# First norm of a two-block model: input loads, square sums and synchronisation rearranged

### What is the reference?

```python
def rmsnorm(x, g):
    x32 = x.astype(jnp.float32)
    y = x32 * lax.rsqrt(jnp.mean(x32 * x32, axis=-1, keepdims=True) + EPS)
    return (y * g.astype(jnp.float32)).astype(x.dtype)

h = jnp.concatenate([meta, x], axis=1)      # 272 x 2048
hn = rmsnorm(h, norm_mix[0])
z = hn @ ab_w_in                            # 2048 x 5120, the first projection
...
```

### What does the change do?

The input comes in two column halves, and the transposes of the first eight tiles wait for the first half alone. SyncE, not ScalarE, issues the parameter loads, behind its first four weight parts. VectorE makes all copies to `h`, ScalarE squares each tile as it comes, and TensorE adds the squares of tile k-4 between the transposes; the last four follow. The first three weight splits are placed among these steps, the third within the norm. The parameter transposes and the copies to `vec` stand behind the sums. The meeting "setup" is gone; single semaphores take its place, and the small constants of later stages are made behind the norm.

```diff
@@ -255,10 +255,10 @@
     met = sem("met")
     params_in, masks_made = sem("params_in"), sem("masks_made")
     rows_turned = sem("rows_turned")
-    x_turned, x_kept = sem("x_turned"), [sem(f"x_kept{b}") for b in range(2)]
+    x_turned, x_kept = sem("x_turned"), sem("x_kept")
 
     norm_sq, norm_hi, norm_lo = ({n: sem(f"norm_{what}{n}") for n in which}
-                                 for what, which in (("sq", (0, 4, 5)), ("hi", (0, 1, 2, 3, 5)), ("lo", (0, 1, 2, 3, 5))))
+                                 for what, which in (("sq", (4, 5)), ("hi", (0, 1, 2, 3, 5)), ("lo", (0, 1, 2, 3, 5))))
     norm_sum, norm_std, norm_xn = sem("norm_sum"), sem("norm_std"), sem("norm_xn")
     hid_tap, hid_silu, hid_made = sem("hid_tap"), sem("hid_silu"), sem("hid_made")
     hid_hi_made, hid_lo_made = sem("hid_hi_made"), sem("hid_lo_made")
@@ -289,16 +289,18 @@
 
         eng.sem_inc(passed, 1)
 
-    MEETINGS = order("setup", "ab_out", "ffn0", "cd_out", "ffn1",
+    MEETINGS = order("ab_out", "ffn0", "cd_out", "ffn1",
                      "out")
 
 
-    def load_phase(sp, p):
+    def load_phase(sp, p, between=None):
         n = len(p.parts)
 
         def body(i):
             for v, (u, k0, kt) in enumerate(p.parts):
                 j, w, src = p.base + v, p.jobs[u][1], p.jobs[u][2]
+                if between is not None and v == RING:
+                    between(sp)
                 sp.wait_ge(split, i * n + (j + 1))
                 settle(sp)
                 sp.dma_start(raw[:, j % RING, 0:kt, 0:w], src(i)[:, k0:k0 + kt, :]).then_inc(loaded[j % RING], 16)
@@ -2310,7 +2312,7 @@
     d_row = arena[0:1, 8000:8016]
     stage_out = view(arena, 6144, TOKT, D)
     d_turned, start_v, a_exp = sem("d_turned"), sem("start_vector"), sem("a_exp")
-    input_in = sem("input_in")
+    input_in = [sem(f"input_in{half}") for half in range(2)]
     PARAM_DMAS = 3 + sum((VOFF[name] + n - 1) // P - VOFF[name] // P + 1 for name, n in VECTORS)
 
     def flat_rows(ap):
@@ -2319,11 +2321,15 @@
         return flat.rearrange("(k p) -> k p", p=P)
 
     def start_loads(act):
-        def load(dst, src, arrived=params_in):
-            act.dma_start(dst, src).then_inc(arrived, 16)
-        load(meta_in, a["meta"], input_in)
-        for j in range(TOKT):
-            load(x_in[:, j], a["x"][0, j * P:(j + 1) * P, :], input_in)
+        act.dma_start(meta_in, a["meta"]).then_inc(input_in[0], 16)
+        for half in range(2):
+            c = slice(D // 2 * half, D // 2 * (half + 1))
+            for j in range(TOKT):
+                act.dma_start(x_in[:, j, c], a["x"][0, j * P:(j + 1) * P, c]).then_inc(input_in[half], 16)
+
+    def load_params(sp):
+        def load(dst, src):
+            sp.dma_start(dst, src).then_inc(params_in, 16)
         for name, n in VECTORS:
             src, first, r = flat_rows(a[name]), VOFF[name], 0
             while r < n:
@@ -2335,39 +2341,74 @@
         load(small[:, 1:2], a["ssd_a_log_2"].rearrange("a n -> n a"))
         load(d_row, a["ssd_d_2"])
 
+    x_sq = view(arena, 13600, DK, T)
+    x_squared, vec_made = sem("x_squared"), sem("vec_made")
+
     def start_tensor(pe):
         pe.wait_ge(masks_made, 1)
-        pe.wait_ge(input_in, 16 * (1 + TOKT))
+
+        def square_sum(k):
+            pe.wait_ge(x_squared, k + 1)
+            return nc.tensor.matmul(ps[:, 3, 0:T], ones[:], x_sq[:, k], start=(k == 0), stop=(k == DK - 1))
         for k in range(DK):
+            if k % (DK // 2) == 0:
+                pe.wait_ge(input_in[2 * k // DK], 16 * (TOKT + (k == 0)))
             if k >= 4:
-                pe.wait_ge(x_kept[k % 2], (k - 4) // 2 + 1)
+                pe.wait_ge(x_kept, k - 3)
+                square_sum(k - 4)
             c = slice(k * P, (k + 1) * P)
             nc.tensor.transpose(ps[:, 4 + k % 4, 0:META], meta_in[:, c], ident[0:META, 0:META])
             for j in range(TOKT):
                 mm = nc.tensor.transpose(ps[:, 4 + k % 4, META + j * P:META + (j + 1) * P], x_in[:, j, c], ident[:])
             mm.then_inc(x_turned, 1)
+        for k in range(DK - 4, DK):
+            mm = square_sum(k)
+        mm.then_inc(norm_sum, 1)
         pe.wait_ge(params_in, 16 * PARAM_DMAS)
         for g in range(ROW_GROUPS):
             n = min(P, NROWS - g * P)
             mm = nc.tensor.transpose(ps[:, g // 4, (g % 4) * P:(g % 4) * P + n], rows_in[0:n, g], ident[0:n, 0:n])
         mm.then_inc(rows_turned, 1)
-        nc.tensor.matmul(ps[:, 3, 0:16], ones[0:1, :], d_row, start=True, stop=True).then_inc(d_turned, 1)
+        nc.tensor.matmul(ps[:, 6, 0:16], ones[0:1, :], d_row, start=True, stop=True).then_inc(d_turned, 1)
+
+    START_SPLITS = {8: 0, 12: 1}
 
     def start_vector(dve):
-        for k in range(0, DK, 2):
+        for k in range(DK):
             dve.wait_ge(x_turned, k + 1)
-            nc.vector.tensor_copy(h[:, k], ps[:, 4 + k % 4, 0:T]).then_inc(x_kept[0], 1)
-        for v in range(AHEAD):
-            split_part(dve, ph["ab"], 0, v, PART)
+            nc.vector.tensor_copy(h[:, k], ps[:, 4 + k % 4, 0:T]).then_inc(x_kept, 1)
+            if k in START_SPLITS:
+                split_part(dve, ph["ab"], 0, START_SPLITS[k], PART)
+        dve.wait_ge(norm_std, 1)
+        nc.vector.reciprocal(ps[:, 3, 0:T], ps[:, 3, 0:T])
         dve.wait_ge(rows_turned, 1)
         for b in range((ROW_GROUPS + 3) // 4):
             n = min(512, NROWS - b * 512)
-            nc.vector.tensor_copy(vec[:, b * 512:b * 512 + n], ps[:, b, 0:n])
+            mm = nc.vector.tensor_copy(vec[:, b * 512:b * 512 + n], ps[:, b, 0:n])
+        mm.then_inc(vec_made, 1)
         dve.drain()
+
+        def low(g):
+            t = slice(4 * g, 4 * g + 4)
+            dve.wait_ge(norm_hi[0], g + 1)
+            nc.vector.tensor_tensor(x_lo[:, t, 0:T], xn[:, t], x_hi[:, t, 0:T].bitcast(F32), ALU.subtract).then_inc(norm_lo[0], 1)
+        for g in range(4):
+            for k in range(4 * g, 4 * g + 4):
+                mm = nc.vector.scalar_tensor_tensor(out=xn[:, k], in0=h[:, k], scalar=col("norm_mix", k), in1=ps[:, 3, 0:T],
+                                                    op0=ALU.mult, op1=ALU.mult)
+            mm.then_inc(norm_xn, 1)
+            if g:
+                low(g - 1)
+            if g == 1:
+                split_part(dve, ph["ab"], 0, 2, PART)
+        dve.drain()
+        low(3)
+
+    def late_vector(dve):
         dve.wait_ge(d_turned, 1)
         for hh in range(2):
             rows = slice(64 * hh, 64 * hh + 64)
-            nc.vector.tensor_copy(dskip[rows, :], ps[rows, 3, hh:16:2])
+            nc.vector.tensor_copy(dskip[rows, :], ps[rows, 6, hh:16:2])
         nc.vector.tensor_scalar(omka[:], cols("cd_rw_ka", CW), -1.0, 1.0, ALU.mult, ALU.add)
         nc.vector.tensor_scalar(ommu[:], cols("cd_rw_mu", 26), -1.0, 1.0, ALU.mult, ALU.add)
         for half, name in ((half_w0, "cd_rw_w0"), (half_a0, "cd_rw_a0")):
@@ -2375,14 +2416,26 @@
         dve.wait_ge(a_exp, 1)
         nc.vector.tensor_scalar(small[:, 2:3], small[:, 3:4], -1.0, None, ALU.mult)
 
+    START_ROUNDS = {7: 0, 11: 1}
+
     def start_scalar(act):
-        for k in range(1, DK, 2):
-            act.wait_ge(x_turned, k + 1)
-            nc.scalar.activation(h[:, k], ps[:, 4 + k % 4, 0:T], ACT.Copy).then_inc(x_kept[1], 1)
-        for v in range(AHEAD):
-            round_part(act, ph["ab"], 0, v, PART)
+        for k in range(DK):
+            act.wait_ge(x_kept, k + 1)
+            nc.scalar.activation(x_sq[:, k], h[:, k], ACT.Square).then_inc(x_squared, 1)
+            if k in START_ROUNDS:
+                round_part(act, ph["ab"], 0, START_ROUNDS[k], PART)
+        act.wait_ge(masks_made, 1)
+        act.wait_ge(norm_sum, 1)
+        nc.scalar.activation(ps[:, 3, 0:T], ps[:, 3, 0:T], ACT.Sqrt, bias=eps[:, 0:1], scale=1.0 / D).then_inc(norm_std, 1)
+        for g in range(4):
+            t = slice(4 * g, 4 * g + 4)
+            act.wait_ge(norm_xn, g + 1)
+            nc.scalar.activation(x_hi[:, t, 0:T], xn[:, t], ACT.Copy).then_inc(norm_hi[0], 1)
+            if g == 0:
+                round_part(act, ph["ab"], 0, 2, PART)
         act.wait_ge(params_in, 16 * PARAM_DMAS)
         nc.scalar.activation(small[:, 3:4], small[:, 1:2], ACT.Exp).then_inc(a_exp, 1)
+        act.wait_ge(vec_made, 1)
 
 
     def end_tensor(pe):
@@ -2510,15 +2563,13 @@
         @block.sync
         def _(sp):
             for p in ph.values():
-                load_phase(sp, p)
+                load_phase(sp, p, load_params if p is ph["ab"] else None)
             end_store(sp)
 
         @block.scalar
         def _(act):
             start_loads(act)
             start_scalar(act)
-            meet(act, "setup")
-            norm_scalar(act, 0, 0, True)
             ab_scalar(act)
             meet(act, "ab_out")
             norm_scalar(act, 1, 0, True, "ab_out")
@@ -2542,8 +2593,8 @@
         @block.vector
         def _(dve):
             start_vector(dve)
-            meet(dve, "setup")
```

(8 more changed lines are left out.)

### What does the profiler show before the change?

One profiled execution on the slowest core, in us unless ns is written; L12 is line 12 of the kernel. 1 busy time (PEld: TensorE's weight loads), 2 busy tenths in 40 slices (PEclk: granted clock), 3 DMA queues, 4 the chain that ended last, 5 costly groups with the idle time before them and its releaser, 6 DMA issues.

```text
span 3712.2 us, 76258 instructions
## 1 busy us (share of the span) xinstructions
PE 3532.4 (95%) x29380; PEld 3448.9 (93%) x29380; DVE 2295.6 (62%) x3314; ACT 1832.0 (49%) x2583; POOL 260.0 (7%) x328
## 2 busy tenths in 40 slices
PE   6999899999999899999898999999998999989998
PEld 5989899999999898888888999999997999989998
DVE  3897566556665534666656666566657648655555
ACT  3655455544444534444434555444444555574443
POOL 1772100000000000000003000000010000000000
PEclk9999999999999999999999999999999999999999
DMA  4555566566656544222125665666664655547774
GB/s 128 169 149 155 148 176 177 167 187 181 176 165 178 157 137 108 58 64 58 52 69 154 181 181 172 196 181 182 174 183 120 165 154 142 156 129 200 193 196 139
DMA packets 1103456, 561.77 MB, mean 151 GB/s; under 512 B 23012, under 2 KB 1101430, under 8 KB 1102982
## 3 DMA queue, kind: packets, MB, share of 16 engines
q1 hardware_dynamic: 1100672, 553.98, 53.2%
q10 hardware_dynamic: 1957, 2.83, 0.2%
q0 software_dynamic: 624, 2.13, 0.2%
HBM read 556.77 MB, written 2.10 MB: 151 GB/s over the span
## 4 chain that ended last, share of the span: by engine, by line
issue 90%; POOLq 7%; PE 2%; DVE 1%; ACTq 0%; ACT 0%; POOL 0%; DMA 0%; DVEq 0%
POOLq L822 4%; POOLq L483 1%; PE ps L497 1%; ACTq L2323 0%; PE ps L438 0%; PE ps L440 0%; PE ps L439 0%; DVE arena L528 0%; PE ps L2347 0%; POOLq L2492 0%; DVE ps L524 0%; POOLq L2495 0%; POOLq L2419 0%; POOLq L486 0%; PE ps L492 0%
## 5 line engine op out<-in xcount | busy, mean ns | idle before, releaser
L322 DVE TENSOR_TENSOR w_lo<-raw,w_hi 128x1024 fp32r<-128x1024 f32 (+1 forms) x1136 | 1349.6, 1199 | 852.3 <-ACT w_hi L316 845.1
L316 ACT ACTIVATE w_hi<-raw 128x1024 fp32r<-128x1024 f32 (+1 forms) x1136 | 1142.4, 1015 | 600.6 <-PE ps L356 346.1
L354 PE MATMUL ps<-x_hi,w_hi 128*128 128x272 f32 (+1 forms) x2816 | 804.6, 286 | 18.1 <-DVE x_lo L522 18.1
L438 PE MATMUL ps<-x_hi,w_hi 128*128 128x256 f32 (+1 forms) x2640 | 755.5, 286 | 54.5 <-DVE w_lo L322 22.0
L355 PE MATMUL ps<-x_lo,w_hi 128*128 128x272 f32 (+1 forms) x2816 | 804.0, 286 | 0.0
L356 PE MATMUL ps<-x_hi,w_lo 128*128 128x272 f32 (+1 forms) x2816 | 804.0, 286 | 0.0
L439 PE MATMUL ps<-x_lo,w_hi 128*128 128x256 f32 (+1 forms) x2640 | 747.5, 283 | 0.0
L440 PE MATMUL ps<-x_hi,w_lo 128*128 128x256 f32 (+1 forms) x2640 | 747.2, 283 | 0.0
L438 PEld LDWEIGHTS ps<-x_hi,w_hi 128*128 128x128 f32 x2640 | 502.9, 190 | 62.4 <-DVE w_lo L322 23.6
L354 PEld LDWEIGHTS ps<-x_hi,w_hi 128*128 128x128 f32 x2816 | 535.6, 190 | 19.8 <-issue 19.7
L355 PEld LDWEIGHTS ps<-x_lo,w_hi 128*128 128x128 f32 x2816 | 535.6, 190 | 0.0
(11 more groups left out here) (502 smaller groups left out, 4803.9 us busy)
## 6 DMA issues: line engine op xcount, KB each, us to landing
raw<-ffn_w_up SPq DMA_DIRECT2D x352, 512.0 KB, 4.6
raw<-w_in SPq DMA_DIRECT2D x232, 512.0 KB, 3.8
raw<-cd_w_in SPq DMA_DIRECT2D x100, 512.0 KB, 3.8
raw<-ffn_w_down SPq DMA_DIRECT2D x128, 384.0 KB, 3.3
raw<-ab_w_in SPq DMA_DIRECT2D x80, 512.0 KB, 3.9
raw<-ffn_w_down SPq DMA_DIRECT2D x128, 320.0 KB, 3.3
raw<-w_out SPq DMA_DIRECT2D x48, 512.0 KB, 4.1
raw<-ab_w_out SPq DMA_DIRECT2D x32, 512.0 KB, 4.0
```

The costliest lines, as they stand in the source:

```text
L316: nc.scalar.activation(w_hi[:, j % SLOTS, 0:kt], raw[:, j % RING, 0:kt], ACT.Copy).then_inc(rounded, 1)
L322: nc.vector.tensor_tensor(w_lo[:, j % SLOTS, 0:kt], raw[:, j % RING, 0:kt], w_hi[:, j % SLOTS, 0:kt].bitcast(F32), ALU.subtract).then_inc( ...
L354: nc.tensor.matmul(acc, w_hi[:, j % SLOTS, k, 0:w], mh, start=first, stop=False)
L438: nc.tensor.matmul(acc, w_hi[:, j % SLOTS, k, 0:w], mh, start=(k0 + k == 0), stop=False)
```

### How fast was the old version?

| | us |
|---|---|
| time, median of 3 runs | 3724.99 |
| lowest and highest | 3712.22 to 3731.72 |
| the profiled execution, its time | 3713.86 |
| its span | 3712.2 |
| PE busy | 3532.4 (95%) |
| DVE busy | 2295.6 (62%) |
| ACT busy | 1832.0 (49%) |
| L322 DVE `w_lo`, 1136 of them, mean of one | 1.199 |
| L316 ACT `w_hi`, 1136 of them, mean of one | 1.015 |

### Did it help?

About level: a run takes 0.48% less time than it did.

| | before | after |
|---|---|---|
| median of 9 runs each, us | 3722.53 | 3695.74 |
| lowest to highest | 3708.58 to 3731.72 | 3690.28 to 3714.82 |
| ratio after / before, 95% interval | | 0.9952, 0.9936 to 0.9968 |
| span of the profiled execution | 3712.2 | 3713.1 |
| first product begins (L438 before, L440 after) | 55.64 | 38.15 |

A forecast was written before the change was run, and what follows sets the result against it. The start, a series of inputs, transposes, parameter transposes and sums before the first product, was taken as the bound: normalisation 15.9 us earlier, against one weight split of 1.2, net 14.7; 3724.99 less 14.7 gives 3710 us, range 3698 to 3720.

The forecast's parts named there:

- The gain reaches the end nearly whole: Whole kernel: TensorE is busy throughout the last stretch before 110 us, so time saved before the first product reaches the end.
- Half of the input at 7.5 us: Start: half of the inputs there at about 7.5 us, estimated from 10.93 for all.
- Chain of 23.6 us, sums ending at 31.1: Start: four tiles at 0.82, twelve with a sum at 1.47, four sums at 0.65; sums end at 31.1, not 48.4.
- The rival, that gaps would drop TensorE to half clock and cost 9 us: Interleaved chain: 23.6 us doubles to 47.2, sums end at 54.7, kernel 3734 us; chance of slower 0.03.
- Root, reciprocal and copies behind the sums, 3.9 us: Behind the sums: 2.5 us to the reciprocal's end, parameter transposes beside it, then copies of 1.41, ending at 35.0.
- One weight split, 1.2 us against: Norm: one weight split, 1.2 us, moves into it from ahead and could stop TensorE after its first group.
- The late vector work ahead of the fourth split: Before the fourth weight split: the late vector work fits in a slack of two buffered parts.
- The meeting: Start: its removal listed with that of the stop and the separate squaring, without a price of its own.

The follow-up runs named there:

- second session: Changed kernel unedited (10 runs) against the kernel before (25 runs), one session on one chip: medians 3698.08 and 3714.51 us, ratio 0.9958.
- two variants in which the parameters were there before the sums had ended: Changed kernel with ScalarE issuing the parameters, 3705.20 us (10 runs); changed kernel with all sums behind the transposes, 3703.15 us (1 run).

### Why was the prediction right on the size, and where its steps missed?

The forecast was 3710 us, 14.7 us or 0.39% less than 3724.99, with 0.65 on staying within half a per cent. Measured were 0.48% (0.32 to 0.64, so a little over half a per cent is not excluded) and, in a second session, 0.42% (0.20 to 0.63). The mechanism held: the old start was a series, and the change overlaps or removes parts of it. The median of 3695.74 us itself lies 2.3 us below the range of 3698 to 3720; the second session's 3698.08 against 3714.51 shows that medians move by as much. That the size came out so near owes something to luck: the chain of transposes and sums took 4.4 us less than forecast, while the input came 1.6 us later and the stretch behind the sums took 1.3 us more.

**Main cause of the gain.** In the old start TensorE went from its first transpose at 10.93 us to its last sum of squares at 48.4 in 37.5 us; now it takes 19.2. Of the 18.3 us, 13.8 were time in which this chain stood: 5.06 in which ScalarE was still issuing loads (until 18.4) and then loading a table (1.28 us) before it could copy, and 8.7 between the last transpose and the first sum, filled by parameter transposes, weight splits, copies, the meeting of all engines and the squaring. The other 4.5 are TensorE's clock, since both kernels transpose and sum the same. With the lead taken as how much earlier than in the old kernel's profile the same matmul begins at 586 us, the change leads by 17.0 to 17.8 us in its two profiles. The largest single part is the issuing moved off ScalarE: with it alone undone 9.4 to 10.3 us of the lead were gone. With it alone done, in the old kernel, the lead was 4.3 us, because TensorE then waited 3.88 us for the parameters, and their transposes and copies and the meeting still stood ahead of the squares and sums. What moving those alone brings was not measured.

**The gain reaches the end nearly whole.** Right by the timed runs: 17.9 us by the ratio of the first session and 15.6 by that of the second, against a lead of 17.0 to 17.8 us behind the start. The reason given, TensorE busy throughout, was read from 100 to 110 us and is not so everywhere: up to the matmul at 586 us it waited 12.8 us for weight splits in the old kernel and 15.9 in the changed one, and the lead there was still 17.0 us. The profile of after ended at 3713.1 us, as late as before. Its last stage ran at one matmul in 117.8 ns instead of 113.3, at full granted clock. The same kernel profiled again ran at 113.3 and ended at 3687.8. The pace differs between executions of one kernel; why, is open.

**Half of the input at 7.5 us.** Missed by 1.6 us: the first half let TensorE start at 9.06, 1.9 us earlier than all of it had. Five profiles of kernels with the input in halves begin at 8.98 to 9.29, three with the input whole at 10.93 to 11.59, with either engine issuing the parameters in both groups.

**Chain of 23.6 us, sums ending at 31.1.** This is the step that failed in size. It took 19.2 us and ended at 28.2. The 0.65 us a sum was read as one price and is a mean of two: 0.9 at half clock and 0.45 at full, 32 instructions (two to a sum) spaced 0.45 us until 43.8 us and 0.23 afterwards. The 0.82 of a transposed tile is a price at half clock, and 0.53 at full. The forecast took both for prices at full clock (its rival doubles them for half clock). PEclk does read 1.00 there, but the durations contradict it. With the measured prices a tile with its sum costs 1.74 us at half clock (forecast 1.47) and 0.99 at full.

**The rival, that gaps would drop TensorE to half clock and cost 9 us.** It had the sign wrong. TensorE was at half clock already, before and after, and the interleaved chain brought it up: full from 17.2 us. With the sums put behind the transposes again the full clock came at 26.1 us and the first product 3.4 to 4.3 us later. With 72 idle-time matmuls added to the old kernel and nothing else changed, its first product came 4.6 us earlier. In the first of these two runs the transposes, 13 us of them without a pause, did not raise the clock, and it rose once the sums ran behind them. The Trainium skill, "TensorE: Matmul & The Clock Gate", Part 4: PE-mode transpose, says that the full clock does not engage for transposes, as they do not count as busy time in the same way. On the rise the trace agrees: 0.69 us a pair at 9.2 us and at 21.7. It does not mean that transposes run only at half clock: in the old kernel with extra matmuls, whose clock was full when they began, they took 0.44 us a pair from 21.8 to 27.5 us, and the clock stayed up.

**Root, reciprocal and copies behind the sums, 3.9 us.** They took 5.2 (28.2 to 33.45). The table load of the root, 1.28 us, had been done in the shadow of the sums (at 40.81, with the root at 48.42); now it begins at 28.31, after the last sum. Whether an order of ScalarE's waits could hide it again was not tried. The parameter transposes took 1.37 instead of 2.35 at full clock, but waited 0.61 us for the last parameter, which SyncE issued only at 27.64; the forecast had no such wait. It cost nothing: from the last sum to the first product it was 9.9 us in both profiles of the changed kernel, and as much in two variants in which the parameters were there before the sums had ended.

**One weight split, 1.2 us against.** Right in kind: TensorE has pauses of 0.83 and 1.14 us after its first two groups that it did not have. The lead, 17.5 us at the first product, dips to 16.4 within the first tiles and is 17.0 at 586 us, less than 1.2 down: the old kernel worked at half clock for 5.2 us of its products (55.6 to 60.8), the new one for 2.9 (38.15 to 41.1). In the second profile, with 8.6 us at half clock, it fell from 18.4 to 16.4 and was 17.8 at 586 us. The late vector work ahead of the fourth split cost nothing, as forecast: behind the two pauses TensorE did not wait again until 181 us.

**The meeting** was put at nothing by itself, and nearly is: put back, with the root and the reciprocal behind it, it lengthened the way from the last sum to the first product by 1.4 us, from 9.9 to 11.3.

### What carries over to other kernels?

While it issued some forty parameter loads, until 18.4 us, ScalarE did nothing else here, and the transposes waited for it. In a like case give the issuing to the engine that is not in the first chain, and look at what the last load it issues will hold up. When TensorE's first work is transposes, try ordinary matmuls among them early: here that brought the full clock at 17.2 us instead of 26.1. A part undone alone and the same part done alone can be worth different amounts (9.4 to 10.3 us against 4.3 here), as long as the rest of the series stands in its way. Price a TensorE operation from rows at the clock at which it will run, and check a PEclk of 1.00 at the start of a trace against the spacing of equal instructions.

### What did the runs show of the hardware?

- Up to the first clock record of a trace, 17.2 us after and 43.8 us before, TensorE ran at half clock while PEclk read 1.00. Transposes alone, from 9.0 to 22.2 us without a pause in the changed kernel with its sums behind them, and from 11.6 to 25.0 in the old kernel with SyncE issuing the parameters, left it there; with sums among them it rose at 17.2 us (15.2 in the second profile).
- A full clock once granted was kept through transposes: from 21.8 to 27.5 us, 0.53 us a tile instead of 0.83, in the old kernel with extra matmuls ahead of them.
- With the first product at 38.15 us the clock came back at 41.1 us in one profile of the changed kernel; with the first product at 37.25 it came back at 45.9 in the other. The same program on the same data differs so.
- The last stage's matmuls of 256 columns are spaced 113.3 ns in six of the eight profiled executions and 117.8 in two, at full granted clock and with TensorE busy throughout. It is worth some 13 us a run, nearly as much as the whole change.
